# Filler parts of the samples' attention taken in pairs

### What is the reference?

```python
def diff_attention(q, k, v, lam):
    ...
        s = jnp.einsum("bqhmd,bkhmd->bhmqk", qi, k).astype(jnp.float32) * scale
        p = jax.nn.softmax(s, axis=-1)
        a = p[:, :, 0] - lam * p[:, :, 1]
        return jnp.einsum("bhqk,bkhe->bqhe", a.astype(v.dtype), v)
...
def conv_ffn(h, p):
    a, g = jnp.split(h @ p["w_up"], 2, axis=-1)
    a = lax.conv_general_dilated(a, p["conv_w"][:, None, :], ...) + p["conv_b"]
    return (jax.nn.gelu(a) * g) @ p["w_down"]
...
def trunk_layer(x, cond, ctx_k, ctx_v, rope, p, lam_init):
    ...
    mix, k_own, v_own = token_mixers(h, ctx_k, ctx_v, rope, p, lam_init)
    x = x + g1 * rmsnorm(mix, p["g_post_mix"])
    h = rmsnorm(x, p["g_pre_ffn"]) * (1 + sc2) + sh2
    x = x + g2 * rmsnorm(conv_ffn(h, p), p["g_post_ffn"])
```

### What was edited?

`due` rounds the number of parts that are to be done up to an even number. All four engines that walk the filler (TensorE, ScalarE, VectorE, GpSimd) use it. A beat then takes no part or two, where it took one, and now and then two.

```diff
     def due(t, i):
 
-        return min(t["parts"], t["parts"] * (i + 1) // (len(t["steps"]) - 12))
+        return min(t["parts"], (t["parts"] * (i + 1) // (len(t["steps"]) - 12) + 1) // 2 * 2)
```

### Where does the old version spend its time?

One profiled execution on the slowest core, in us unless ns is written; L12 is line 12 of the kernel. 1 busy time (PEld: TensorE's weight loads), 2 busy tenths in 40 slices (PEclk: granted clock), 3 DMA queues, 4 the chain that ended last, 5 costly groups with the idle time before them and its releaser, 6 DMA issues.

```text
span 3301.2 us, 70842 instructions; the slowest of 8 cores (3268.5 to 3301.2 us)
## 1 busy us (share of the span) xinstructions
PE 2806.5 (85%) x24388; PEld 1564.0 (47%) x24388; DVE 1492.6 (45%) x3670; ACT 1953.6 (59%) x2945; POOL 543.3 (16%) x1084
## 2 busy tenths in 40 slices
PE   2588886878486899989899979799998899998998
PEld 1244433433354555544555544555553455553443
DVE  1354426554313455226555225545324555324865
ACT  1343334442472888763888762878873688872643
POOL 2243303121101100012100012100001211001111
PEclk9799996978797999999999999899999899999999
DMA  9899797765877233255233244223235324244453
GB/s 170 216 226 192 142 202 191 218 178 144 224 203 212 106 110 123 92 169 173 81 123 123 92 156 172 101 91 126 82 117 207 115 91 139 91 138 147 163 193 116
DMA packets 134014, 491.67 MB, mean 149 GB/s; under 512 B 16064, under 2 KB 43200, under 8 KB 106944
## 3 DMA queue, kind: packets, MB, share of 16 engines
q1 hardware_dynamic: 129488, 439.43, 41.2%
q0 software_dynamic: 4176, 47.71, 10.1%
HBM read 468.33 MB, written 88.75 MB: 169 GB/s over the span
## 4 chain that ended last, share of the span: by engine, by line
PE 60%; DVE 10%; issue 8%; ACT 7%; DMA 7%; POOL 3%; SPq 3%; DVEq 0%; ACTq 0%; POOLq 0%
PE B L511 16%; PE S L490 9%; PE B L589 8%; PE S L359 6%; PE B L359 6%; PE B L661 5%; ACT pTf L911 4%; PE B L365 3%; PE S L365 3%; DMA xb<-xs 2%; DMA ring<-Wscr 2%; DVE tb L1415 1%; DMA KV<-Vscr 1%; ACT junk L750 1%; POOL st L1561 1%
## 5 line engine op out<-in xcount | busy, mean ns | idle before, releaser
L911 ACT ACTIVATE pTf<-S 128x1024 bf16<-128x1024 f32 (+1 forms) x1328 | 1223.8, 978 | 244.9 <-PE S L490 241.5
L511 PE MATMUL B<-KV,pTf 128*128 128x129 bf16 x10048 | 719.2, 225 | 5.7 <-ACT ov L902 2.8
L511 PEld LDWEIGHTS B<-KV,pTf 128*128 128x128 bf16 x10048 | 597.4, 100 | 151.9 <-issue 145.9
L490 PE MATMUL S<-qT,KV 64*128 64x256 bf16 (+1 forms) x5312 | 445.7, 274 | 137.3 <-ACT pTf L911 88.7
L589 PE MATMUL B<-h2f,ring 128*128 128x512 bf16 x1752 | 440.7, 382 | 18.6 <-DVE z L1383 18.6
L490 PEld LDWEIGHTS S<-qT,KV 64*128 64x128 bf16 x5312 | 189.0, 95 | 439.7 <-issue 408.8
L1559 POOL TENSOR_SCALAR st<-st 128x1 f32<-128x1 f32 x356 | 90.6, 254 | 1554.0 <-DVE ov L1281 1289.8
L1561 POOL TENSOR_TENSOR st<-st,mhalf 128x1 f32<-128x1 f32 x356 | 229.2, 644 | 53.8 <-POOL st L1559 1.8
L589 PEld LDWEIGHTS B<-h2f,ring 128*128 128x128 bf16 x1752 | 158.0, 98 | 151.9 <-issue 22.5
L359 PE MATMUL S<-hT,ring 128*128 128x512 bf16 (+1 forms) x1024 | 222.3, 377 | 5.6 <-ACT hT L779 3.2
L750 ACT ACTIVATE junk<-xb 128x1024 bf16<-128x1024 f32 x82 | 86.6, 1056 | 226.1 <-DMA xb<-xs 161.3
(11 more groups left out here) (193 smaller groups left out, 3387.9 us busy)
## 6 DMA issues: line engine op xcount, KB each, us to landing
ring<-Wscr SPq DMA_DIRECT2D x182, 1024.0 KB, 5.9
KV<-Vscr SPq DMA_DIRECT2D x120, 390.0 KB, 4.2
KV<-Kscr SPq DMA_DIRECT2D x120, 384.0 KB, 3.4
xb<-xs SPq DMA_DIRECT2D x66, 512.0 KB, 8.3
Wscr<-w_t POOLq DMA_DIRECT2D x27, 1024.0 KB, 15.1
X1scr<-xb SPq DMA_DIRECT2D x24, 512.0 KB, 9.7
xb<-X1scr SPq DMA_DIRECT2D x24, 512.0 KB, 6.9
Vscr<-KV SPq DMA_DIRECT2D x9, 1040.0 KB, 17.3
```

The source lines that it names most:

```text
L490: j = e.matmul(out=PB[2 * P + mm][:, kt * Tq:(kt + 1) * Tq], lhsT=K[r, c0 + kt * 128:c0 + kt * 128 + 128], rhs=qT[r, h, a * Tq:(a + 1) * T ...
L511: j = e.matmul(out=PB[4 + s][:, mm * 129:(mm + 1) * 129], lhsT=pT[(a0 + i) % 4][:, mm, kt * Tq + s * 128:kt * Tq + s * 128 + 128], rhs=V, ...
L911: e.activation(out=pT[x % 4][:, :, 0:2 * Tq], in_=S[x % 2][:, :].rearrange("p (m c) -> p m c", m=2)[:, :, 0:2 * Tq], func=AF.Exp, scale=0. ...
```

### How long did it take before?

| what | value |
| --- | --- |
| time, median of 3 runs | 3295.83 us |
| the profiled execution's own time | 3303.18 us |
| its span on the slowest core | 3301.2 us |
| TensorE matmuls, busy | 2806.5 us (85%) |
| ScalarE, busy | 1953.6 us (59%) |
| VectorE, busy | 1492.6 us (45%) |
| GpSimd, busy | 543.3 us (16%) |
| chain that ended last | PE 60%, DVE 10%, issue 8%, ACT 7%, DMA 7% |

### Faster or slower?

The kernel now needs 8.3% more time.

| what | before | after |
| --- | --- | --- |
| time, median of the undisturbed runs | 3295.83 us | 3569.73 us |
| ratio, 95% interval | | 1.0835 (1.081 to 1.0859) |
| span of the profiled execution, slowest core | 3301.2 us | 3567.8 us |
| TensorE matmuls, busy | 2806.5 us (85%) | 2843.1 us (80%) |
| ScalarE, busy | 1953.6 us (59%) | 1939.4 us (54%) |

The profile before is of core 1, the one after of core 2, each the slowest of its execution.

The account below looks back on a forecast made before the run. The prediction took TensorE to set the pace in the samples' attention, with ScalarE close behind. It added 130 us for three tiles' up projections and some 45 us for the fourth tile and down projections, giving 3470 us, range 3405 to 3530.

Parts of the forecast that it names:

- 0.4 us lost by each pair of beats: Samples' attention: beats of 3.3 and 1.56 us alternate on TensorE, ScalarE's 1.9 us outlasts the short one; TensorE waits 0.4 us.
- the term for the fourth tile: Fourth tile, split cleanly, and the down projections: 0.4 us lost a pair, some 45 us together.
- The other term: Up projections of three tiles: four-beat loops of about 12.2 us against 10.2, over 22 loops in three tiles, 130 us.
- The split of the pairs in three tiles: Nine parts ahead of the up projection: ScalarE's copy of a joins its matmuls' beat, ahead of exponentials; 12.2 us against 10.2.
- The rival that it named: Attention: ScalarE's waits fit its spare 20 of 150 us, TensorE keeps the pace, 3296 us; within 0.2% had chance 0.04.

### Why was the prediction wrong?

It foresaw slower, by the right mechanism, at 3470 us with a range to 3530; the kernel took 3570 us, 275 us more than before where 175 were forecast. The term that was mis-sized is the 0.4 us lost by each pair of beats, a long one and a short one. Point by point:

**The main cause.** With two filler parts in one beat and none in the next, a short beat of TensorE is shorter than ScalarE's two exponentials, and scores may run only two steps ahead because one of their two PSUM buffers must be freed by an exponential. The pace is then set by a loop over both engines (values, two parts, scores, two exponentials, scores) and not by TensorE's work alone. TensorE's scores wait 252.5 us for exponentials where they waited 89.2 us, and four beats, plain ones before, rose from 9.82 to 12.51 us in the second sample tile. Uneven beats on TensorE alone, with the other engines as before, cost 178 of the 275 us; pairs on all engines that keep the halves of `a` and of `g` together cost 205 us. With half of each exponential left out, the loss of the change falls from 275 to about 90 us (50 to 130), and the tile whose pairs are clean loses nothing in its up projection. The Trainium skill, Perfetto Trace Analysis, section Optimization Strategy, says that the same gap repeating on the engine that should be saturated can mean that buffers are too few for the next tile; the 0.52 us gaps that repeat before the scores agree with that, but no run gave the scores a further buffer.

**The step that failed: 0.4 us lost per pair of beats.** The prediction took a short beat for 1.56 us of TensorE's work, in which ScalarE's 1.9 us is the longer, and added 0.4 us. A clean pair takes 5.71 us in the chain after, against 4.91 us for two plain beats before (one filler part in each): 0.80 us. Over the whole attention of the first sample tile, 378 us before and 426 after in 144 beats, it is 0.67 us a pair on the mean. Two things were mis-sized. A beat before was put at 2.55 us and a plain one is 2.46. And the exponentials do not run beside the whole short beat: the first starts 0.55 us after the scores ahead of it have begun (1971.61 to 1972.16), the two take 1.94 us, and scores resume 0.14 us after the second ends (1974.11 to 1974.25). From scores to next scores that is 2.64 us where 1.56 + 0.4 = 1.96 were allowed. So the term for the fourth tile (in time the first, the one split cleanly) and the down projections, some 45 us together, came out as 48 us for that tile's whole attention and 16, 16 and 14 us for the other three down projections: 94 us. The other term, 130 us for the up projections of the three split tiles, came out as 58 + 74 + 56 = 188 us.

**The split of the pairs in three tiles.** ScalarE's copy of `a` was said to wait for matmuls of its own beat, giving 12.2 us per four beats in place of 10.2. The wait is there, 2.01 us in 15 of the 22 rounds (of four filler parts each) of the second sample tile, and the median round is 12.51 us in place of 9.82: right mechanism, 2.7 us where 2.0 was said (2.4 on the mean, since some rounds have a beat less). Beginning the pairs at an odd part, which undoes the split, brings the ratio from 1.0835 to 1.0623, that is back some 70 us. By the prediction's own price, 0.4 us for each of two pairs in 22 loops of three tiles, 53 of its 130 us were alternation; so it gave alternation 45 + 53 = 98 us and the split itself 77. The runs gave 205 and some 70: it is the price of alternation that failed, by half, and not that of the split.

**What it left out.** The third sample tile works off the first one's FFN, which has eight small matmuls of the halo (L606) ahead of each `a`. They take a bank of the same two, so that with split pairs `a` or its halo needs the bank of a `g` whose product VectorE has yet to form. The timeline of the changed kernel, core 2, third sample tile, shows this:

```profile
2300.54 0.69 DVE L1383 SCALAR_TENSOR_TENSOR z<-tb,B 128x512 bf16<-128x512 f32 x1
2301.37 0.34 PE L606 MATMUL B<-h2e,ring 128*128 128x2 bf16 x8 [1.56 <-DVE z L1383]
...
2315.28 1.03 PE L589 MATMUL B<-h2f,ring 128*128 128x512 bf16 x4 [0.84 <-DVE z L1383]
```

TensorE waits 1.56 and 0.84 us for VectorE in the stretch shown. That tile's up projection grew by 74 us, the second's and fourth's by 58 and 56: some 17 us more. The mean granted clock of that stage was 0.97, where it was 0.99 before; an estimate of that part is 0.02 * 310 = 6 us. With the pairs split cleanly its excess over the second tile is 18 us, as it was before (16 us); in the change it is 32.

**The rival that it named** (ScalarE's waits fit into its spare time) is shown false: ScalarE's busy share in such a window fell from 131 to 107 of 150 us, and TensorE still waited for it. Spare time that lies in the long beat is of no use to the short one.

**What stays open.** The parts do not add up. Taking pairs on ScalarE, VectorE and GpSimd alone, with TensorE even, also cost 275 us, part of it by a lower clock (0.92, 0.93 and 0.90 in three tiles' up projections of 288, 296 and 296 us, where the changed kernel has 1.00, 0.97 and 1.00). An estimate of that part from these means: 0.08 * 288 + 0.07 * 296 + 0.10 * 296 = 73 us, if all of that time were TensorE's work. So a share of the change's loss is one that either half of it would bring alone; how the 275 us divide between them cannot be said more sharply than by the 178, 205 and 70 us above. The 205 and 178 us each hold some 25 us in which TensorE waits for VectorE ahead of the down projection (1.7 us before, 3.6 in the changed kernel); what these waits cost in the end was not separated, so the 70 us for the split may be too low. TensorE alone in the pairs as the change splits them was not tried, nor scores that run further ahead, which would test the loop from its other side.

### What carries over to other kernels?

Where two engines hand tiles back and forth through a double buffer and both are near full (here 97% and 87% of a window), look at the length of each beat and not at their mean: the short beat of one must not be shorter than the other's work in it. Give filler in the smallest parts that fit every beat, and if parts must be grouped, check for each consumer whether its part now stands in the same beat as the producer's. Halving the suspected engine's work in both kernels is a cheap test of whether a loss comes from such a loop.

### What did the runs show of the hardware that was not expected?

In the kernel where ScalarE, VectorE and GpSimd alone took pairs, TensorE waited 1.75 us in one piece for an exponential; within about a microsecond of the end of that wait the granted clock was 0.50, that is 1.2 in place of 2.4 GHz, and it was 1.00 again four microseconds later. Sixteen values that took 1.09 us elsewhere took 1.91 us there. It came back through three tiles, whose up projections had a mean clock of 0.92, 0.93 and 0.90; in the second sample tile the clock fell so after 14 of 21 such waits. In the changed kernel the waits of that tile for exponentials were mostly 0.88 and 0.52 us apiece, and the clock was 1.00 over its up projection; three waits of 1.81, 1.52 and 1.51 us there, one for an exponential and two for VectorE, left it at 1.00. The Trainium skill, TensorE: Matmul & The Clock Gate, section HAM oscillation — how this bites in real kernels, tells of a kernel whose TensorE waits for transfers again and again, falls to the half-rate clock and starts the next stretch slow, and of the cost being paid every time. The clock of this run, 1.00, 0.50 and 1.00 again, agrees with the pattern, though the waits are for exponentials and the cost was paid in two rounds of three.
